# Turning 52 of 64 normed blocks by transposing DMAs in a two-layer encoder kernel

**Trace summary.** How to read it: one execution, slowest core, us unless ns; L and a number is a source line. 1 busy time by engine, 2 the same in 40 slices (tenths; PEclk the granted TensorE clock), 3 DMA queues, 4 the chain that set the end, 5 groups by cost and what they waited for, 6 DMA issues and landing times.

```text
span 1338.2 us, 18796 instructions; the slowest of 8 cores (1331.3 to 1338.2 us)
## 1 busy us (share of the span) xinstructions
PE 1303.0 (97%) x6452; PEld 601.1 (45%) x6452; DVE 582.7 (44%) x806; ACT 503.1 (38%) x779; POOL 230.7 (17%) x509
## 2 busy tenths in 40 slices
PE   6899999999999999999999999999999999999997
PEld 2344444444444444444444444444444444444443
DVE  4888535666653355223462445323363322221122
ACT  5888446887542242221252242221143111111111
POOL 3323222000221130011131121011021102000000
PEclk9999999999999999999999999999999999999999
DMA  8899799535776459527487639826286629963032
GB/s 187 162 189 207 159 207 162 94 65 86 190 192 142 138 111 170 103 48 128 87 227 150 151 98 164 147 34 110 62 212 166 156 96 168 172 111 52 16 112 95
DMA packets 53231, 178.13 MB, mean 133 GB/s; under 512 B 6161, under 2 KB 6289, under 8 KB 52882
## 3 DMA queue, kind: packets, MB, share of 16 engines
q0 software_dynamic: 30672, 97.14, 46.4%
q1 hardware_dynamic: 22320, 79.73, 17.2%
q10 hardware_dynamic: 146, 0.05, 0.0%
HBM read 240.47 MB, written 33.55 MB: 205 GB/s over the span
## 4 chain that ended last, share of the span: by engine, by line
PE 87%; DMA 4%; DVE 4%; issue 2%; POOL 1%; ACT 1%; DVEq 0%; ACTq 0%; POOLq 0%; SPq 0%
PE psum L919 42%; PE psum L990 23%; PE psum L928 11%; PE psum L978 7%; DMA wring<-w_outs 2%; PE psum L958 2%; PE psum L1000 2%; DMA WORK<-hbuf 1%; DMA WORK<-x 1%; DVE WORKB L1214 1%; DVE psum L1182 1%; DVE WORK L1203 1%; POOL wring L1383 1%; DVE A L1286 0%; DMA VEC<-vecs 0%
## 5 line engine op out<-in xcount | busy, mean ns | idle before, releaser
L919 PE MATMUL psum<-XN,wring 128*128 128x512 bf16 x2816 | 632.2, 379 | 7.0 <-DVE A L1220 3.4
L919 PEld LDWEIGHTS psum<-XN,wring 128*128 128x128 bf16 x2816 | 273.3, 98 | 332.6 <-issue 10.2
L990 PE MATMUL psum<-wring,A 128*128 128x512 bf16 x1408 | 307.3, 379 | 0.0
L1220 DVE TENSOR_TENSOR A<-A,psum 128x512 bf16<-128x512 bf16 x176 | 120.2, 685 | 300.6 <-PE psum L919 299.6
L1048 ACT ACTIVATE A<-psum 128x512 bf16<-128x512 f32 x176 | 104.8, 597 | 370.2 <-PE psum L919 370.1
L928 PE MATMUL psum<-XN,wring 128*128 128x512 bf16 x896 | 209.8, 383 | 5.9 <-DMA wring<-e_in 4.2
L990 PEld LDWEIGHTS psum<-wring,A 128*128 128x128 bf16 x1408 | 137.1, 98 | 162.1
L1182 DVE TENSOR_TENSOR psum<-psum,GAIN 128x1024 f32<-128x1024 f32 x63 | 77.6, 1232 | 255.9 <-ACT WORKB L1022 255.9
L1022 ACT ACTIVATE WORKB<-psum 128x1024 bf16<-128x1024 f32 x63 | 64.5, 1023 | 325.0 <-PE psum L990 245.4
L1359 POOL TENSOR_SCALAR STAT<-STAT 128x1 f32<-128x1 f32 x143 | 31.8, 222 | 680.5 <-ACT WORKB L1022 509.7
L928 PEld LDWEIGHTS psum<-XN,wring 128*128 128x128 bf16 x896 | 86.1, 98 | 112.2 <-issue 13.7
(11 more groups left out here) (124 smaller groups left out, 611.3 us busy)
## 6 DMA issues: line engine op xcount, KB each, us to landing
wring<-w_gu POOLq DMA_DIRECT2D x88, 512.0 KB, 18.1
hbuf<-WORK SPq DMA_DIRECT2D x48, 512.0 KB, 5.7
WORK<-hbuf SPq DMA_DIRECT2D x48, 512.0 KB, 5.9
wring<-w_dn POOLq DMA_DIRECT2D x44, 512.0 KB, 7.7
WORK<-x SPq DMA_DIRECT2D x32, 512.0 KB, 8.8
wring<-e_in POOLq DMA_DIRECT2D x40, 256.0 KB, 12.4
wring<-w_outs POOLq DMA_DIRECT2D x20, 512.0 KB, 5.6
out<-WORK SPq DMA_DIRECT2D x15, 512.0 KB, 2.9
```

Of the source, the lines that this page charges most:

```text
L919: ins = e.matmul(ps(s.bank), lhsT=W[:, c, s.up * P:(s.up + 1) * P], rhs=XN[s.half][:, c, toks(s.tile)], start=(c == 0), stop=(c == KC - 1))
L990: ins = e.matmul(ps(it.pair + q), lhsT=A[:, it.b // 4, c, blk(it.b % 4)], rhs=W[:, c % 2, q * NT:(q + 1) * NT], start=(c == 0), stop=(c == ...
L1220: e.tensor_tensor(out=a, in0=a, in1=ps(s.bank), op=ALU.mult).then_inc(sems["up"], 1)
```

**Old kernel.**

- time, median of 3 runs: 1341.22 us (1340.22 to 1343.55)
- the profiled execution's own time: 1339.76 us
- its span, slowest core: 1338.2 us (cores: 1331.3 to 1338.2 us)
- PE busy: 1303.0 us, 97% of the span
- DVE, ACT, POOL busy: 44%, 38%, 17%
- chain that ended last: PE, DMA, DVE: 87%, 4%, 4%
- L1000, TensorE transpositions: 512 matmuls, 40.6 us busy
- L1043, ScalarE copies to XN: 64, 64.7 us busy
- DMA engines, mean share, 0 to 130 us: 0.94
- the same, 130 to 400 us: 0.70
- the same, 400 to 490 us: 0.49

**Computes.**

```python
D_MODEL, SEQ, DEPTH, FFN_HIDDEN = 1024, 2048, 2, 2816

def rms_norm(x, g):
    xf = x.astype(jnp.float32)
    return (xf * lax.rsqrt(jnp.mean(xf * xf, axis=-1, keepdims=True) + RMS_EPS)).astype(x.dtype) * g

def swiglu(h, w_gate, w_up, w_down):
    return (jax.nn.silu(h @ w_gate) * (h @ w_up)) @ w_down

for layer in range(DEPTH):
    hn = rms_norm(h, norm_mix_pre[layer])
    # even: a gated linear recurrence and a gated short convolution behind hn @ w_in
    # odd:  multi-window pooling and a chunked spatial gate behind hn @ w_in
    m = even_mixer(hn, ...) if layer % 2 == 0 else odd_mixer(hn, ...)
    h = h + rms_norm(m, norm_mix_post[layer])
    f = swiglu(rms_norm(h, norm_ffn_pre[layer]), w_gate[layer], w_up[layer], w_down[layer])
    h = h + rms_norm(f, norm_ffn_post[layer])
```

**Change tried.** The plain block steps (52 of the 64 normed blocks) no longer call `turned` and `evicted`. After the block is normed, SyncE waits for VectorE's norm and for the last TensorE reader of that tile of `XN`, and issues one transposing DMA from the block's `WORKB` buffer to `XN`. The readers of `XN` wait on a semaphore of the block instead of ScalarE's count. The 12 blocks of the first part keep TensorE's transposition.

```diff
@@ blocks
             if i >= 1:
                 self.pre2(its[i - 1])
+                self.turned_by_dma(its[i - 1])
             if i + ahead < len(its):
                 self.hload(its[i + ahead])
-            if i >= lag:
-                self.turned(its[i - lag])
-                self.evicted(its[i - lag])
             yield 1
         self.pre1(its[-1])
         self.pre2(its[-1])
+        self.turned_by_dma(its[-1])
         yield 1
-        for it in its[len(its) - lag:]:
-            self.turned(it)
-            self.evicted(it)
+        for _ in range(lag):
             yield 1
@@
+    def turned_by_dma(self, it):
+        if not it.normed:
+            return
+        self.turns[it.b] += 1
+        done = (f"tn{it.b}", 16 * self.turns[it.b])
+        self.add("dma_turn", it=it, read=("pe", self.xn_read.get((it.half, it.b // 4), 0)), done=done)
+        j = it.xt
+        self.give_up_b((done,), 2 * j, 2 * j + 1)
+        self.xnv[(it.half, it.b)] = done
+
+    def normed_blocks(self, half, blocks):
+        waits = {}
+        for b in blocks:
+            name, count = self.xnv[(half, b)]
+            waits[name] = max(waits.get(name, 0), count)
+        return tuple(waits.items())
@@ gated, inproj
-        xv = max(self.xnv[(half, b)] for b in range(4 * tile, 4 * tile + 4))
+        xv = self.normed_blocks(half, range(4 * tile, 4 * tile + 4))
+        self.xn_read[(half, tile)] = pv
@@ TensorE: gated, inproj, sp_v
-                    pe.wait_ge("xe", s.xv)
+                    pe.wait_through(s.xv)
@@ SyncE
+                elif s.kind == "dma_turn":
+                    it = s.it
+                    sp.wait_ge("xn", it.xv)
+                    sp.wait_ge(s.read[0], s.read[1])
+                    e.dma_start_transpose(out=XN[it.half][:, :, blk(it.b)], in_=xt(it.xt)).then_inc(sems[s.done[0]], 16)
                 elif s.kind == "hstore":
```

More of the change, by code:

```diff
@@ L127, in __init__ @@
         self.xnv = {}
+        self.xn_read = {}
+        self.turns = [0] * NB
         self.yv = {}
@@ L570, in evicted @@
         self.add("evict", it=it)
-        self.xnv[(it.half, it.b)] = it.ev
+        self.xnv[(it.half, it.b)] = ("xe", it.ev)
+    def turned_by_dma(self, it):
[13 more added lines that the diff above has]
+        return tuple(waits.items())
     def gated(self, u, hc, tile, up):
@@ L766, in odd @@
             s["VN"], s["VNf"] = self.tmpb(("pe", self.n["pe"]))
-            self.add("sp_v", s=s, unit=uv, xv=self.xnv[(half, b)])
+            self.xn_read[(half, b // 4)] = self.n["pe"]
+            self.add("sp_v", s=s, unit=uv, xv=self.normed_blocks(half, (b,)))
             self.use(uv)
@@ L855, in build_program @@
             sems[f"w{k}"] = st.enter_context(nc.semaphore(f"weights{k}"))
+        for k in range(NB):
+            sems[f"tn{k}"] = st.enter_context(nc.semaphore(f"turned{k}"))
         for k in range(NHST):
```

**Estimate beforehand.** The prediction took TensorE to bound the kernel, busy for 97% of the span. From 1341.2 us it took 22.9 us for 52 turns and added 6 us for landing latency at seams: 1324 us, range 1308 to 1372 us.

**Outcome.** The kernel now needs 7.2% more time.

The changed kernel takes 1437.85 us (median of 4 runs, 1433.03 to 1444.07), the kernel before beside it 1340.72 us. The ratio is 1.0723, with a 95% interval of 1.0674 to 1.0773: 97.1 us slower. In some executions the four cores of one half of the chip together ran at a lower clock and ended later; the times, medians and numbers of runs given here leave those out.

A forecast was written before the change was run, and what follows sets the result against it.

The forecast's parts named there:

- TensorE bounds the kernel and a turn costs it 0.44 us: Down-projections: 44 matmuls take 9.50 us but blocks follow every 9.94 us; TensorE is busy 97% of the span.
- All 22.9 us of the 52 turns are on the path: Whole kernel, also beside gated matmuls: removing 52 turns at 0.44 us each saves 22.9 us of TensorE's time.
- A transfer costs the DMA engines 3 us of their time, and they have room on average: DMA engines: a transposing transfer costs four times a plain one's 0.76 us; 52 take 158 us, 12% on top of 64%.
- The turn lands in 5 to 9 us: SyncE's queue: landing taken as 5 to 9 us, from 512 KB transfers landing after 5.7 to 8.8 us.
- Seams cost 1 to 3 us each, 6 in all: Two down-projection seams, after first output projections, second half's eight normed blocks: exposed landing costs 1 to 3 us each, 6 together.
- The strongest way to the other side: Transposing transfers hold all DMA engines 10 us or more, weights and loads come late: near 1385 us; chance of slower 0.30.
- What the sum put at nothing: Sum 1341.2 - 22.9 + 6 has no term for late weights and loads; only the way to the other side names them.

**Why the prediction was wrong.**

The prediction forecast 1324 us; 1437.85 us was measured, 97.1 us slower than before. The main cause: the last normed block of a group of down-projections was turned by a DMA that landed 35.4 and 31.2 us after its issue, while a next matmul needed it at once. Its 1056 short packets took turns, packet for packet, with the weight loads that are issued in the same few microseconds. With those weight loads held until the turn had landed, one wait more and nothing else, the kernel went from 1437.85 to 1378.12 us, and the first such turn landed in 7.46 us.

**TensorE bounds the kernel and a turn costs it 0.44 us: right.** In the changed kernel the eight down-projection blocks follow each other every 9.50 us instead of 9.94. With only 14 of the down-projection blocks turned by DMA the kernel took 1333.97 against 1340.19 us, 0.44 us for each turn.

**All 22.9 us of the 52 turns are on the path: right for the down-projections, but it was given back and more.** For the turns beside gated matmuls no run shows the gain by itself. If it was all there, 97.1 + 22.9 = 120 us were lost elsewhere. TensorE's waits on turns and on what stood behind them make 92.2 us of it. About 9.5 us are matmuls at a lower clock: the three groups of matmuls on both sides of the waits were busy 3.8, 3.6 and 2.1 us longer with the same counts. In the 37 us around one of the long waits the mean granted clock was 0.63, so part of it ran at 1.2 instead of 2.4 GHz; the first 8 matmuls after the wait took 3.57 us where the same 8 take 1.89. The rest, some 18 us, was not split; a part of it is late residual loads, as one in the output projections landed 15.22 us after its issue and TensorE waited 5.0 us behind it.

**A transfer costs the DMA engines 3 us of their time, and they have room on average: on the safe side.** It was 2.0 us per turn. But neither the average load nor the bytes say how late one transfer lands.

**The turn lands in 5 to 9 us: this step failed.** The median was 6.2 us, but the turns that someone waited for were the slow ones, 17 to 35 us. The number came from transfers of the same queue over the whole kernel, which have some 9 packets for each DMA engine (22,320 packets, about 144 for each 512 KB), where a turn has 66. With plain copies in pieces of 256 bytes instead of turns (65 packets an engine) the two copies at the ends took 31.5 and 29.2 us; with pieces of 1024 bytes (17 packets) 14.0 and 11.4 us: 0.37 us per packet, as long as one weight packet takes (0.36 us in that stretch). So most of the size could have been estimated before: the page of before gives the weights' queue 30,672 packets in 46.4% of 16 engines over 1338.2 us, 0.32 us each, and one of them for each of 66 pieces makes 21 us.

**Seams cost 1 to 3 us each, 6 in all: this term of the sum was mis-sized, by a factor of about 15.** The places were named rightly, all four. Together TensorE waited 92.2 us there, 56.2 of them at the two ends of the down-projections. Before the change TensorE turned the last block right between two gated steps, in 0.45 us.

**The strongest way to the other side was a transfer that holds all engines for 10 us or more, near 1385 us: wrong mechanism, right root.** The rival was a turn whose small pieces fill the DMA engines by themselves. Small pieces were the cause, but at the ends of the down-projections they cost latency behind another queue and not capacity: at its fastest a turn lands in 3.0 us, and the loss came to over twice the 44 us that this way would have cost.

**What the sum put at nothing: the delay of other transfers.** Even where nobody needs a turn soon, it comes with delays of others. With 38 turns by DMA and the urgent 14 back on TensorE the kernel took 1345.8 us, where 1324 was to be expected; in the output projections a residual load landed 18.3 us after issue where the one in its place before took 12.4, ScalarE waited 11.4 us for a buffer that a late turn still held, and TensorE waited up to 9.2 us. To issue the loads ahead of the turns did not help (1347.3 us). Putting those output blocks back on TensorE too gave the 1333.97 us. Whether the DMA engines are simply full there or the load waits behind an earlier turn in the same queue stays open.

**What to carry to other kernels.**

Before moving work to DMA, count packets per DMA engine and multiply by the packet time of whatever queue is busy at that moment. Here that product, 66 times 0.37 us, was 24 of the 31 to 35 us of latency, and the average landing time hid it. Ask it for the transfer that has the nearest reader, and look at what is issued in the same microseconds; the end of a group is often where freed buffers set off a burst of loads. Here the saved 0.44 us per block was worth having only inside the down-projections, where the weights were in place and no burst of weight loads ran beside the turn.

**What the runs showed of the hardware.**

- A transposing DMA of 128 x 1024 bf16 from one on-chip buffer to another lands in 3.0 us at best, a plain copy in pieces of the same length in 2.9 us; medians in the full kernels are 6.2 and 5.8 us. The Trainium skill (Advanced Engine Details and Errata, section "X-Bar Transpose (TRN2)") has transposing DMAs as fast as regular ones; for landing times these runs agree. For the time of the DMA engines they do not: q1 took 332 us with 52 turns and 293 us with 52 plain copies in pieces of the same length, 0.75 us more for each. The section also expects 350 to 400 GB/s. Here the 14 turns in the down-projections raised q1 from 230.2 to 251.7 us of all engines, 1.5 us per 262,144 bytes, about 170 GB/s. In the profile's view of the same kernel from 455.96 to 457.20 us, where a turn moves by itself, it is 167 to 230 GB/s, and 291 to 546 for the plain transfers in the 1.1 us before 455.6 us; the measurement decides.
- Its issue costs SyncE more than a plain one: 1.23 us at least and 1.51 us at the median, against 0.59 and 0.60 us, and up to 9.2 us in the changed kernel, where the plain copies stayed under 1.0 us.
- The granted clock followed TensorE's pauses. After waits of 7.1, 9.6 and 30.4 us the next 8 matmuls took 3.57 us, after one of 25.8 us 3.25 us, after one of 2.4 us 2.62 us; without a wait they take 1.89 us. In the 37 us around the wait of 30.4 us the mean granted clock was 0.63, between the levels of 1.2 and 2.4 GHz.
